# A first MLP layer in seven products per pair of tiles, with the output and MLP stages joined

**Profile.** The page is one execution under the profiler, slowest core; times in us unless marked ns, Lnnn a source line. Parts: engine busy times, 40 slices in busy tenths (PEclk is TensorE's granted clock), DMA queues, the critical chain, the costliest instruction groups (busy, mean ns, idle before and its releaser), DMA issues. The chain is left out here.

```text
span 1730.9 us, 34492 instructions
## 1 busy us (share of the span) xinstructions
PE 1643.6 (95%) x14983; PEld 857.5 (50%) x15178; DVE 769.0 (44%) x1061; ACT 562.3 (32%) x884; POOL 451.3 (26%) x236
## 2 busy tenths in 40 slices
PE   4998999998999998999999999999999999999997
PEld 2444666666545555544444455444444444444443
DVE  5597666666325455313111486433232323232338
ACT  5323544454324555411312165421211212120300
POOL 1231322222110112123422122742323333232310
PEclk9999999999999999999999999999999999999999
DMA  9851001000111200312110311420202021112002
GB/s 354 265 199 41 16 4 39 4 28 28 27 46 28 62 1 1 126 58 61 48 36 25 110 49 47 137 86 25 73 24 73 25 72 36 61 36 85 1 1 97
DMA packets 105773, 109.69 MB, mean 63 GB/s; under 512 B 2592, under 2 KB 82610, under 8 KB 105394
## 3 DMA queue, kind: packets, MB, share of 16 engines
q1 hardware_dynamic: 105648, 107.82, 19.2%
HBM read 101.52 MB, written 4.19 MB: 61 GB/s over the span
## 5 line engine op out<-in xcount | busy, mean ns | idle before, releaser
L218 PE MATMUL tokens_ps<-a_hi,z 128*128 128x512 bf16 x878 | 228.5, 379 | 0.9
L674 PE MATMUL ff_ps<-ff_hi,c_lo 128*128 128x512 bf16 x503 | 190.6, 379 | 0.6
L674 PE MATMUL ff_ps<-ff_hi,c_hi 128*128 128x512 bf16 x501 | 189.9, 379 | 1.4 <-DVE z L2619 0.9
L674 PE MATMUL ff_ps<-ff_lo,c_hi 128*128 128x512 bf16 x501 | 189.9, 379 | 0.6
L2619 DVE TENSOR_TENSOR z<-ff_ps,z 128x512 f32<-128x512 f32 x128 | 88.3, 690 | 205.0 <-PE ff_ps L674 204.3
L2515 ACT ACTIVATE ff_r<-tokens_ps,cols 128x1024 f32<-128x1024 f32 x30 | 33.4, 1114 | 421.4 <-PE tokens_ps L218 414.4
L2441 POOL TENSOR_TENSOR z<-z 128x1024 bf16<-128x1024 f32 x28 | 62.3, 2225 | 345.1 <-ACT z L2437 345.1
L218 PEld LDWEIGHTS tokens_ps<-a_hi,z 128*128 128x128 bf16 x896 | 87.6, 98 | 105.8
L2607 DVE TENSOR_TENSOR ff_r<-ff_r 128x1024 f32<-128x1024 f32 x32 | 41.1, 1284 | 219.2 <-ACT ff_r L2515 219.2
L218 PE MATMUL tokens_ps<-a_lo,z 128*128 128x512 bf16 x438 | 131.1, 379 | 0.5
L195 POOL TENSOR_TENSOR mg_wlo<-mg_stage,mg_whi 128x1024 bf16<-128x1024 f32 x21 | 45.6, 2175 | 149.9 <-ACT mg_whi L191 149.9
(11 more groups left out here) (420 smaller groups left out, 3219.2 us busy)
## 6 DMA issues: line engine op xcount, KB each, us to landing
ff_st<-w_ff SPq DMA_DIRECT2D x8, 2048.0 KB, 7.7
z<-w_ff SPq DMA_DIRECT2D x30, 512.0 KB, 4.0
ada_w<-w_ada SPq DMA_DIRECT2D x6, 2048.0 KB, 8.2
z<-w_in SPq DMA_DIRECT2D x18, 512.0 KB, 4.4
z<-w_ada SPq DMA_DIRECT2D x8, 1024.0 KB, 13.5
mg_stage<-w_in SPq DMA_DIRECT2D x16, 512.0 KB, 4.0
zs_stage<-w_in SPq DMA_DIRECT2D x8, 512.0 KB, 8.2
ada_w<-w_ada SPq DMA_DIRECT2D x4, 1024.0 KB, 13.5
```

The costliest lines, as they stand in the source:

```text
L218: last = pe.matmul(out[:, h * HALF:(h + 1) * HALF], w[:, kt, :], a[:, slot, h * HALF:(h + 1) * HALF], start=(x == 0 and y == 0), stop=(x = ...
L674: last = pe.matmul(out, a[:, slot, at], w[:, x, n], start=(x == 0 and y == 0), stop=(x == k - 1 and y == 2))
```

**Old kernel.**

- time, median of 3 (lowest, highest): 1732.8 us (1730.94, 1733.28)
- the profiled execution, span of its trace: 1730.9 us
- TensorE matmul busy: 1643.6 us (95%)
- VectorE busy: 769.0 us (44%)
- ScalarE busy: 562.3 us (32%)
- GpSimd busy: 451.3 us (26%)
- mean granted TensorE clock: 0.989 of full speed
- first matmul of the second layer, last one: starts at 1140.0 us, at 1720.8 us

**Computes.**

```python
    return merged @ w_out
...
    x = _layernorm(DEEPNORM_ALPHA * x + g1 * mix, ln1_g, ln1_b)
    h = _modulate(x, sh2, sc2)
    ff = jnp.square(jax.nn.relu(h @ w_ff1 + b_ff1)) @ w_ff2 + b_ff2
    return _layernorm(DEEPNORM_ALPHA * x + g2 * ff, ln2_g, ln2_b)
```

**Change tried.** The first layer is computed for a pair of tiles of hidden units (256) at a time. The matrices are cut in two both ways: the 1024 inputs into K0, K1, the 256 hidden units into N0, N1, the 1024 tokens into T0, T1. The four quarters C11, C12, C21, C22 of the result come from seven products of 12 matmuls each (Winograd's form of Strassen's scheme) instead of eight. The scheme needs sums of weight blocks (VectorE, `weight_sums`) and of activation blocks (`sums`, into `b_hi`, `b_lo`), and sums of the products (VectorE, in `pair`). The first two tiles of hidden units stay as before. Token tiles are taken in the order 0, 4, 1, 5, 2, 6, 3, 7, so that the two tiles whose blocks are summed are neighbours; the sums of the first two pairs of token tiles are made on GpSimd and those of the last two on VectorE. The output and MLP stages become one block, `phase_tail`, with shared buffers, and its loops are unrolled. The second-layer weights come in two loads of 1024 KB per group instead of one of 2048 KB, through one staging buffer (`st2`) of half the size. The last token tile's modulation is all on ScalarE. The kernel is built with `dynamic_dma_scratch_size=1024`. The second layer's matmuls on TensorE are as before.

```diff
+K0, K1 = slice(0, PAIRS), slice(PAIRS, KT)
+N0, N1 = slice(0, P), slice(P, 2 * P)
+T0, T1 = slice(0, HALF), slice(HALF, SEQ)
+FF_ORDER = (1, 2, 6, 7, 5, 4, 3)
+NTH = {n: x for x, n in enumerate(FF_ORDER)}
+QUARTERS = ((0, 0), (1, 1), (1, 0), (0, 1))
+C11, U2, U3, C22, C21, C12 = range(1, 7)
+def ff_operands(g, w):
+    return {1: (w.a_hi[:, K0, :], w.a_lo[:, K0, :], g.a_hi[:, K0, T0], g.a_lo[:, K0, T0]),
+            2: (w.a_hi[:, K1, :], w.a_lo[:, K1, :], g.a_hi[:, K1, T0], g.a_lo[:, K1, T0]),
+            3: (w.s_hi[:, K1, N0], w.s_lo[:, K1, N0], g.a_hi[:, K1, T1], g.a_lo[:, K1, T1]),
+            4: (w.d_hi, w.d_lo, g.b_hi[:, K1, T1], g.b_lo[:, K1, T1]),
+            5: (w.s_hi[:, K1, N1], w.s_lo[:, K1, N1], g.b_hi[:, K0, T0], g.b_lo[:, K0, T0]),
+            6: (w.s_hi[:, K0, N0], w.s_lo[:, K0, N0], g.b_hi[:, K0, T1], g.b_lo[:, K0, T1]),
+            7: (w.s_hi[:, K0, N1], w.s_lo[:, K0, N1], g.b_hi[:, K1, T0], g.b_lo[:, K1, T0])}
+def ff_product(pe, g, w, n, out, onto=False):
+    whi, wlo, bhi, blo = ff_operands(g, w)[n]
+    for kt in range(PAIRS):
+        for y, (m, b) in enumerate(((whi, bhi), (whi, blo), (wlo, bhi))):
+            last = pe.matmul(out, m[:, kt, :], b[:, kt, :], start=(kt == 0 and y == 0 and not onto), stop=(kt == PAIRS - 1 and y == 2),
+                             skip_group_check=True)
+    return last
+def ff_set(a, d, s_hi, s_lo):
+    w = Net()
+    w.a_hi, w.a_lo, w.d_hi, w.d_lo, w.s_hi, w.s_lo = a[:, 0], a[:, 1], d[:, 0], d[:, 1], s_hi, s_lo
+    return w
+def ff_sums(eng, st, k):
+    if k == 0:
+        return eng.tensor_tensor(st[:, K1, N1], st[:, K0, N1], st[:, K1, N1], ALU.add)
+    if k == 1:
+        return eng.tensor_tensor(st[:, K0, N1], st[:, K0, N0], st[:, K0, N1], ALU.subtract)
+    if k == 2:
+        return eng.tensor_tensor(st[:, K0, N0], st[:, K1, N1], st[:, K0, N0], ALU.subtract)
+    return eng.tensor_tensor(st[:, K1, N0], st[:, K1, N0], st[:, K0, N0], ALU.subtract)
+ORD = [t + h * (TT // 2) for t in range(TT // 2) for h in range(2)]
...
+        ps, turned = g.ps, g.wide
+        halves = lambda two: [t[:, h * HALF:(h + 1) * HALF] for t in two for h in range(2)]
+        narrow, ps2 = halves(g.ps), halves(turned)
+        bank = lambda banks, x, n: banks[(2 * x + (0, 1, 2, 3, 0, 1, 0)[NTH[n]]) % 4]
...
+        EARLY_AT, NEXT_AT, NEXT_SUMS = (1, 2), 4, 5
+        SUMS_AT = {4: 0, 6: 1}
...
+        def sums(eng, i):
+            of1, of2 = piece_of[2 * i], piece_of[2 * i + 1]
+            b11, b21, b12, b22 = of1[:, K0, :], of1[:, K1, :], of2[:, K0, :], of2[:, K1, :]
+            wait(eng, 2 * i + 1, "lo")
+            eng.tensor_tensor(b22, b22, b12, ALU.subtract).then_inc(s["sums"], 1)
+            eng.wait_ge(s["sums"], 4 * i + 1)
+            eng.tensor_tensor(b12, b12, b11, ALU.subtract).then_inc(s["sums"], 1)
+            eng.wait_ge(s["sums"], 4 * i + 2)
+            eng.tensor_tensor(b11, b22, b11, ALU.add).then_inc(s["sums"], 1)
+            eng.wait_ge(s["sums"], 4 * i + 3)
+            eng.tensor_tensor(b21, b11, b21, ALU.subtract).then_inc(s["sums"], 1)
+
+        def sum_low(eng, i, x):
+            of, to, hi, done = (piece_of[2 * i + 1], at(2 * i), "xhi", "xlo") if x == 0 else (piece_of[2 * i], at(2 * i + 1), "yhi", "ylo")
+            eng.wait_ge(s[hi], i + 1)
+            eng.tensor_tensor(g.b_lo[:, :, to], of, g.b_hi[:, :, to], ALU.subtract).then_inc(s[done], 1)
...
+            def piece(p):
+                if not inside(p):
+                    return
+                wait(act, p, "turn")
+                if p >= NR:
+                    act.wait_ge(s["xlo"], (p - NR) // 2 + 1)
+                    act.wait_ge(s["ylo"], (p - NR) // 2 + 1)
+                for kt in range(KT):
+                    act.activation(piece_of[p][:, kt, :], turned[p % 2][:, kt * P:(kt + 1) * P], ACT.Identity,
+                                   bias=g.ada[:, ADA["sh2"] + kt:ADA["sh2"] + kt + 1],
+                                   scale=g.ada[:, ADA["sc2"] + kt:ADA["sc2"] + kt + 1]).then_inc(s["hf"], 1)
+                wait(act, p, "hf")
+                act.activation(g.a_hi[:, :, at(p)], piece_of[p], ACT.Copy).then_inc(s["hi"], 1)
+
+            def sum_high(i):
+                wait(act, 2 * i + 1, "mm")
+                act.wait_ge(s["sums"], 4 * i + 2)
+                act.activation(g.b_hi[:, :, at(2 * i)], piece_of[2 * i + 1], ACT.Copy).then_inc(s["xhi"], 1)
+                act.wait_ge(s["sums"], 4 * i + 4)
+                act.activation(g.b_hi[:, :, at(2 * i + 1)], piece_of[2 * i], ACT.Copy).then_inc(s["yhi"], 1)
...
+                if p in SUMS_AT:
+                    sum_high(SUMS_AT[p])
+                if p == NEXT_SUMS:
+                    act.wait_ge(s["ws"], 4)
+                    act.activation(set1.s_hi, next_st, ACT.Copy).then_inc(s["wsh"], 1)
+            second(LAST)
+            sum_high(2)
+            piece(LAST)
...
+            def first_high(q, w, used):
+                act.wait_ge(s_wl, (q - 1) * 16)
+                if used:
+                    act.wait_ge(s_prod, (q - 2) * NP)
+                act.activation(w.d_hi, st1[:, K1, N1], ACT.Copy).then_inc(s_wah, 1)
+                act.activation(w.a_hi, st1[:, :, N0], ACT.Copy).then_inc(s_wah, 1)
+
+            def sums_high(q, w):
+                act.wait_ge(s_ws, (q - 1) * 4)
+                act.activation(w.s_hi, st1, ACT.Copy).then_inc(s_wsh, 1)
...
+            def pair(gr, par, x, n, early=None, late=None):
+                act.wait_ge(s_prod, n * NP + 1)
+                act.wait_ge(s_c, n * 6)
+                act.activation(u2, quads(bank(narrow, x, 1)), ACT.Copy).then_inc(s_p1, 1)
+                for k in range(4):
+                    relu(gr, x, n, k)
+                    if k == 0 and early:
+                        early()
+                    high(par, x, n, k)
+                    if k == 1 and late:
+                        late()
 
...
+                def early():
+                    if more:
+                        first_high(gr * 2 + 2, sets[0], True)
+
+                def late():
+                    second_high(gr, to, 1)
+                    if more:
+                        sums_high(gr * 2 + 2, sets[0])
+
+                pair(gr, to, 1, gr * 2, early, late)
...
+            for p in range(TT):
+                if p in LOW_AT:
+                    for x in range(2):
+                        sum_low(pool, LOW_AT[p], x)
+                low(pool, p - 2)
+                if p in SUMS_AT:
+                    sums(pool, SUMS_AT[p])
+                if p in EARLY_AT:
+                    cut_early(pool, p - EARLY_AT[0])
+                if p == NEXT_AT:
...
+            def first_low(q, w):
+                pool.wait_ge(s_wah, (q - 1) * 2 - 1)
+                pool.tensor_tensor(w.d_lo, st1[:, K1, N1], w.d_hi, ALU.subtract).then_inc(s_wal, 1)
+                pool.wait_ge(s_wah, (q - 1) * 2)
+                pool.tensor_tensor(w.a_lo, st1[:, :, N0], w.a_hi, ALU.subtract).then_inc(s_wal, 1)
...
+            scale(LAST, 1)
+            sums(dve, 2)
+            keep(LAST)
+            wait(dve, LAST - 1, "lo")
+            low(dve, LAST)
+            sums(dve, 3)
+            sum_low(dve, 3, 1)
...
+            def weight_sums(q, k):
+                if k == 0:
+                    dve.wait_ge(s_wal, (q - 1) * 2)
+                else:
+                    dve.wait_ge(s_ws, (q - 2) * 4 + k)
+                ff_sums(dve, st1, k).then_inc(s_ws, 1)
...
+            def pair(n, x, banks, free, after_c11=None, late=None):
+                of = lambda p: quads(bank(banks, x, p))
+                dve.wait_ge(s_p1, n + 1)
+                product(n, 2)
+                free(0)
+                dve.tensor_tensor(quarter(0, 0), u2, of(2), ALU.add).then_inc(s_c, 1)
+                if after_c11:
+                    after_c11()
+                product(n, 6)
+                dve.wait_ge(s_c, n * 6 + C11)
+                dve.tensor_tensor(u2, u2, of(6), ALU.add).then_inc(s_c, 1)
+                square(n, 0)
+                product(n, 7)
+                dve.wait_ge(s_c, n * 6 + U2)
+                dve.tensor_tensor(u3, u2, of(7), ALU.add).then_inc(s_c, 1)
+                if late:
+                    late()
+                product(n, 5)
+                dve.wait_ge(s_c, n * 6 + U3)
+                free(1)
+                dve.tensor_tensor(quarter(1, 1), u3, of(5), ALU.add).then_inc(s_c, 1)
+                square(n, 1)
+                product(n, 4)
+                free(2)
+                dve.tensor_tensor(quarter(1, 0), u3, of(4), ALU.subtract).then_inc(s_c, 1)
+                square(n, 2)
+                product(n, 3)
+                free(3)
+                dve.tensor_tensor(quarter(0, 1), u2, of(3), ALU.add).then_inc(s_c, 1)
+                square(n, 3)
 
...
+            def step(i, par, last, more):
+                gr = i + 1
                 if not last:
-                    group(i + 1)
```

(234 more changed lines are left out.)

493 lines of the change are left out of this document (204 added, 289 removed).

**After the run.** The kernel now needs 1.2% more time.

The changed kernel takes 1755.05 us (median of 4 runs, 1751.37 to 1756.53) against 1733.04 us (1730.94 to 1735.03): a ratio of 1.012, 95% interval 1.0104 to 1.0135. It is slower by 22 us, where 1730 us was forecast; the time lies above the forecast range.

A forecast was written before the change was run, and what follows sets the result against it. TensorE was taken to bound the kernel where the change acts. 1732.8 - 38.8 (matmuls saved) + 23 (first step) + 2 (clock) + 8 (joint) + 3 (steady groups) = 1730 us, range 1713 to 1746.

The forecast's parts named there:

- The saving: First MLP layer: one product of twelve matmuls fewer in each of 15 pairs, 180 x 0.2156 = 38.8 us, all on the path.
- the 3 us forecast for them: Steady MLP groups: VectorE's four weight sums stand before C22, for which product 3 waits; about 0.5 us a group, 3 in all.
- the clock: First step of the MLP: after standing idle, TensorE loses perhaps 2 us to a lower clock.
- The joint: Output stage up to the MLP: ScalarE waits for GpSimd's sums, last modulation unshared, more 128-column matmuls; 8 us more.
- The wait of the first step: First streamed pair: product 4 waits for C11 behind `scale2(1, 0)`; a 37 us chain, TensorE stands some 23 us.
- strongest way to the slower side: ScalarE's blocked list at tiles 4 and 6 costs 12 us more, C22 2 more in six groups; 1745 us or above.

**Why the prediction was wrong.**

The forecast was 1730 us, no change, with a range of 1713 to 1746; 1755.05 us was measured, 1.2% slower than the 1733.04 us beside it.

**The main cause of the outcome is the order of the engines' lists in two places, and it is shown.** With the first step of the MLP reordered alone, and all work kept, the kernel took 1731.34 us. With GpSimd's sums of activation blocks moved ahead of a later tile's low part alone, it took 1743.73. With both together it took 1721.93 us: 33 us less than the change as made, and faster than the kernel before (1733.14 us beside it). The work that the seven products add is the same in all of them.

**The saving was right.** The forecast took off 180 matmuls at 0.2156 us, 38.8 us. From the first second-layer matmul to the end the changed kernel took 563.6 instead of 590.9 us: 27.3 less, against 31.0 for the 12 products saved there. TensorE was busy 535.67 of 541 us in the steady stage. What is missing there are waits, and the 3 us forecast for them (0.5 us a group, before the product that needs C22) were about right: in each of five groups two matmuls start 0.69 instead of 0.2156 us apart before that product, and two 0.44 us apart in the accumulation behind it, together 3.5 us, at full clock.

**The step that failed worst is the clock, put at "perhaps 2 us": it cost some 13.** From the start of the output stage to the first second-layer matmul the changed kernel took 48.2 us more. Three products less make -7.8, the waits +41.7; 14.3 us are left. An estimate from the granted clocks (0.83 in 60 us, 0.69 in 30, 0.93 in 40) puts TensorE at the lower of its two levels (1.2 and 2.4 GHz) for some 44 us, where the kernel before had 1.00. By the trace's times, 19 of these fell into waits; the other 25 lose half, some 13 us: 7.5 in the output stage and 5 in the first step of the MLP. The last 1 us is the measure of the waits: a matmul is shown as 379 ns while the next could start after 0.2156 us, so each wait is shown 0.16 us too short. After the waits of 11.7 and 9.5 us the matmuls start 0.43 us apart. Before, two waits of 1.1 and 1.9 us did not bring the clock down; afterwards eight of 1.8 to 11.7 us came within 150 us, and each but the one of 1.8 had slow matmuls behind it. The Trainium skill's page TensorE: Matmul & The Clock Gate, section "HAM oscillation — how this bites in real kernels", tells of a kernel that waits for a load between bursts of matmuls, where each next burst starts cold, that is at the lower clock; the traces agree in part: seven of these eight waits had it, but a wait of 3.1 us in the run with both orders mended and four sums left out had none, nor had one of 3.2 us in the run with the sums on VectorE. With the first step's order mended, the time from its first product to the second layer fell by 23.3 us for 19.7 us of waits, so about 4 us of slow matmuls went with them.

**The joint, that is the output stage up to the MLP, was sized too small: 8 us forecast, 15 measured.** TensorE's waits in the output stage were 15.1 us before transposes, 2.4 for a low part and 0.4 of issue, 17.9 in all, against 3.0 us before. The forecast named the right mechanism, ScalarE blocked in its list by GpSimd's sums at two of the eight tiles (positions 4 and 6), but no price was worked out for it, and it missed two things. GpSimd stood idle 8.85 and 14.91 us before it came to the sums, since an unfinished tile's low part was ahead of them. And at position 5, 4.7 us were lost, where VectorE's four weight sums took 8.3 us instead of 2.8, held beside GpSimd's passes. By the Trainium skill's page SBUF — State Buffer, section "Who interferes with whom", a VectorE instruction with two SBUF inputs contends with a GpSimd instruction that reads SBUF, and the shared ports are an exclusive lock; the trace agrees, since four VectorE operations of one single column took 6.49 us beside GpSimd's passes and 0.72 us with GpSimd idle. Making the sums elsewhere is not the remedy: on VectorE they gave 1748.92 us, no better than the 1743.73 with GpSimd's in the better place. Nor did leaving those four weight sums out bring anything clear of the noise (1719.98 us, against 1721.93 with both orders mended and the sums in place): the wait at position 5 fell from 6.2 to 1.3 us, and the next one grew from 1.0 to 5.0.

**The wait of the first step was foreseen and nearly sized, but not all of it.** The forecast chained the passes up to the scaling of the next group's weights (`scale2(1, 0)`), which stands before C11, at 37 us, and expected TensorE to stand 23 us until product 4 (its own terms, 37 less 13, give 24). C11 was ready 36.3 us after the first pair's products, and TensorE stood 21.2 us: 11.7 for the copy `u2`, which the forecast did not have (ScalarE had it behind a split of weights), and 9.5 for C11. Another 3.8 and 1.8 us were lost waiting for C22 of the second streamed and of the first pair. For the 3.8 us VectorE had its four weight sums in front, the cause that the forecast named, but priced for the steady groups alone, at 0.5 us each.

The sum as measured: -38.8 saved, +41.7 waits before the second layer, +14.3 left over there (some 13 half speed, 1 the part of the waits that the rows don't show), +3.7 lost after it, +1.2 before the change (within what runs differ): +22.1 us, as the spans differ. How the 13 us of half speed divide among the single waits was not measured.

The range was too narrow even by the forecast's own reckoning. Its strongest way to the slower side, 12 us more at the joint and 2 us more before C22 in each of six groups, makes 1754 us, and the range ended at 1746. That this is near the measured time is luck: the joint's waits were 7 us over the forecast, and before C22 the steady groups lost about what was forecast.

**What to carry to other kernels.**

When a change fills every engine's list, walk through the first step and the joint between stages one by one: an operation that releases the bottleneck engine must not stand behind a load, nor behind work on a tile that isn't finished. A pure reordering of the lists was worth 33 us here, almost as much as the algebra saves (38.8). Price the waits of the bottleneck engine at more than their length when its clock falls behind them: here 41.7 us of added waits brought some 13 us of half-speed work.

**What was not expected of the hardware.**

The length of a VectorE operation on two SBUF operands says little while GpSimd runs: operations of 128x512 took 2.61, 2.50, 2.50 and 0.69 us in a row, the last with GpSimd idle, and four of 128x1 took 6.49 us. Leaving out the elements of such operations saved 1.8 of 8.3 us. Where GpSimd was idle they took 0.72 us, while the pass just before them had been held beside GpSimd (3.23 us, where it takes 1.21 alone). In the changed kernel four waits of 2.4 to 7 us in the output stage had matmuls at half speed behind them for some microseconds each (0.43 us apart for those of 512 columns), while two waits of 1.1 and 1.9 us before, and in other runs two of 3.1 and 3.2, left the clock behind them at 1.00.
